# Both mixers' output projections by seven products of quadrants instead of eight, and a few vector steps of the two attentions put elsewhere

## The edit

The output projections of both mixers are made in seven-product form, in four slots of seven products each, with new functions for TensorE, ScalarE, VectorE and GpSimd. GpSimd makes the four sums of a slot's weight blocks, in the second attention one at a time behind every second unit. VectorE makes the four sums of token blocks, in the first mixer behind the merging of tiles 4 to 7, in the second at steps 23, 27, 31 and behind the last. In the first attention the rope of the last two tiles moves from ahead of the unit loop to its steps 1 and 2. In the second attention the two late norms are split into two half reciprocals and a product, at steps 3, 5, 7 and 9, 11, 13.

```diff
-        put(n + s, e + 2 * s + 2)
+        put(n + s, e + 7 * s + 7)
...
+        mix_out = v1.rearrange("p j t -> p (j t)").rearrange("p (s c t) -> p s c t", s=3, c=KC // 2)
+
+        def merged_right(name, c):
+
+            return {"P1": merged[:, c, 0:HALF], "P2": merged[:, KC // 2 + c, 0:HALF],
+                    "P3": merged[:, KC // 2 + c, HALF:], "P4": mix_out[:, 2, c], "P5": mix_out[:, 0, c],
+                    "P6": mix_out[:, 1, c], "P7": merged[:, c, HALF:]}[name]
...
+        def out_combine_pool(pool, at, n, q, steps=range(4)):
+
+            i = 16 * at + 4 * q
+            a11, a12, a21, a22 = out_blocks(n)
+            w1, w2, w4 = mixes(n, KC // 2)
+            if 0 in steps:
+                pool.wait_ge(w_loaded[n % RING], 16 * (n // RING + 1))
+                pool.tensor_tensor(w1, a21, a22, ALU.add).then_inc(o_combined, 1)
+            if 1 in steps:
+                pool.wait_ge(o_combined, i + 1)
+                pool.tensor_tensor(w2, w1, a11, ALU.subtract).then_inc(o_combined, 1)
+            if 2 in steps:
+                pool.tensor_tensor(a21, a11, a21, ALU.subtract).then_inc(o_combined, 1)
+            if 3 in steps:
+                pool.wait_ge(o_combined, i + 2)
+                pool.tensor_tensor(w4, a12, w2, ALU.subtract).then_inc(o_combined, 1)
+
+        def out_bases(q):
+
+            return 0 if q % 2 else 4
+
+        def out_mix_dve(dve, at, c, b11, b12, b21, b22, t1, t2, t4):
+
+            i = 4 * (KC // 2 * at + c)
+            dve.tensor_tensor(t1, b12, b11, ALU.subtract).then_inc(o_mixed, 1)
+            dve.wait_ge(o_mixed, i + T1_AT)
+            dve.tensor_tensor(t2, b22, t1, ALU.subtract).then_inc(o_mixed, 1)
+            dve.tensor_tensor(b12, b22, b12, ALU.subtract).then_inc(o_mixed, 1)
+            dve.wait_ge(o_mixed, i + T2_AT)
+            dve.tensor_tensor(t4, b21, t2, ALU.subtract).then_inc(o_mixed, 1)
+
+        def outputs_pe(pe, at, n0, x0, right, first):
+
+            banks = {"P1": 0, "P2": 0, "P6": 1, "P7": 2, "P4": 2, "P5": 3, "P3": 3}
+            for q in range(KC // 2):
+                n, i = n0 + q, 28 * at + 7 * q
+                for name in ("P1", "P6", "P7", "P5", "P2", "P4", "P3"):
+                    if name == "P1":
+                        slot_wait(pe, n)
+                        if q >= 2:
+                            pe.wait_ge(o_quad, i - 14 + 7)
+                    if name == "P6" and q >= 2:
+                        pe.wait_ge(o_quad, i - 14 + 1)
+                    if name in ("P7", "P5") and q >= 2:
+                        pe.wait_ge(x_ready, x0 + 2 * (q - 2) + (1 if name == "P7" else 2))
+                    if name == "P2":
+                        pe.wait_ge(o_copied, 4 * at + q + 1)
+                    if name == "P4":
+                        pe.wait_ge(o_quad, i + 4)
+                    if name == "P3":
+                        pe.wait_ge(o_quad, i + 5)
+                    if name in COMBINED_AT:
+                        pe.wait_ge(o_combined, 16 * at + 4 * q + COMBINED_AT[name])
+                    left = left_of(out_blocks(n), mixes(n, KC // 2))[name]
+                    for c in range(KC // 2):
+                        if q == 0 and name == "P1":
+                            first(c)
+                        elif q == 0:
+                            pe.wait_ge(o_mixed, 4 * (KC // 2 * at + c + 1))
+                        mm = pe.matmul(ps[:, out_bases(q) + banks[name], 0:HALF], left[:, c], right(name, c),
+                                       start=(name in ("P1", "P6", "P7", "P5") and c == 0), stop=(c == KC // 2 - 1),
+                                       skip_group_check=True)
+                    mm.then_inc(tile_done, 1)
+
+        def outputs_act(act, at, e, after):
+
+            for q in range(KC // 2):
+                act.wait_ge(tile_done, e + 7 * q + 1)
+                if q:
+                    act.wait_ge(o_quad, 28 * at + 7 * (q - 1) + 4)
+                act.activation(u2[:, 0, :], ps[:, out_bases(q), 0:HALF], ACT.Copy).then_inc(o_copied, 1)
+                if q:
+                    after(2 * q - 2)
+                    after(2 * q - 1)
+            after(KC - 2)
+            after(KC - 1)
+
+        def outputs_dve(dve, at, norm, e, factor):
+
+            u, c22 = u2[:, 0, :], u2[:, 1, :]
+            for q in range(KC // 2):
+                bank, one, two = out_bases(q), 2 * q + 1, 2 * q
+
+                def step(n):
+                    return 28 * at + 7 * q + n
+
+                def done(n):
+                    dve.wait_ge(tile_done, e + 7 * q + n)
+
+                def quadrant(tile, t, x):
+                    dst = xT[:, tile, t * HALF:(t + 1) * HALF]
+                    return dve.scalar_tensor_tensor(dst, x, factor(tile), dst, ALU.mult, ALU.add)
+
+                dve.wait_ge(o_copied, 4 * at + q + 1)
+                done(2)
+                dve.tensor_tensor(u, u, ps[:, bank + 1, 0:HALF], ALU.add).then_inc(o_quad, 1)
+                dve.wait_ge(o_quad, step(1))
+                quadrant(two, 0, u).then_inc(o_quad, 1)
+                quadrant(one, 1, u).then_inc(o_quad, 1)
+                done(3)
+                dve.tensor_tensor(c22, u, ps[:, bank + 2, 0:HALF], ALU.add).then_inc(o_quad, 1)
+                done(4)
+                dve.wait_ge(o_quad, step(4))
+                dve.tensor_tensor(c22, c22, ps[:, bank + 3, 0:HALF], ALU.add).then_inc(o_quad, 1)
+                dve.wait_ge(o_quad, step(5))
+                quadrant(two, 1, c22).then_inc(o_quad, 1)
+                done(5)
+                quadrant(one, 0, ps[:, bank, 0:HALF]).then_inc(o_quad, 1)
+                done(6)
+                quadrant(two, 0, ps[:, bank + 2, 0:HALF]).then_inc(x_ready, 1)
+                if q:
+                    add_square(dve, norm, 2 * q - 1)
+                done(7)
+                quadrant(one, 1, ps[:, bank + 3, 0:HALF]).then_inc(x_ready, 1)
+                add_square(dve, norm, 2 * q)
+            add_square(dve, norm, KC - 1)
...
-            for m in range(KC):
-                if m % 2 == 0:
-                    slot_wait(pe, n1 + 22 + m // 2)
-                if m >= 4:
-                    pe.wait_ge(x_ready, 2 * KC + m - 3)
-                gemm(ps[:, 4 + m % 4, :], n1 + 22 + m // 2, m % 2, lambda c: merged[:, c, :],
-                     first=(lambda c: pe.wait_ge(s_merge, 3 * (c + 1))) if m == 0 else None)
+            outputs_pe(pe, 0, n1 + 22, 2 * KC, merged_right, lambda c: pe.wait_ge(s_merge, 3 * (c + 1)))
...
-            act.wait_ge(m_last, 6)
-            swap_tiles(5)
...
+                if u < 2:
+                    act.wait_ge(m_last, 6)
+                    swap_tiles(5, (u,))
...
-            dve.wait_ge(m_quad, 5 * 6)
-            rope_tile(5, 0)
-            rope_tile(5, 1)
...
+                if 1 <= u <= 2:
+                    dve.wait_ge(m_quad, 5 * 6)
+                    rope_tile(5, u - 1)
...
+                if m >= KC // 2:
+                    c = m - KC // 2
+                    dve.wait_ge(s_merge, 3 * m + 3)
+                    out_mix_dve(dve, 0, c, merged[:, c, 0:HALF], merged[:, c, HALF:], merged[:, m, 0:HALF],
+                                merged[:, m, HALF:], mix_out[:, 0, c], mix_out[:, 1, c], mix_out[:, 2, c])
+            outputs_dve(dve, 0, 2, e1 + E_OUT1, lambda m: 1.0)
...
+            for q in range(KC // 2):
+                out_combine_pool(pool, 0, n1 + 22 + q, q)
...
+            def late_norm(v, step):
+
+                if step < 2:
+                    half = rbuf[v % 2][:, step * HALF:(step + 1) * HALF]
+                    dve.wait_ge(s_hroot, v + 1)
+                    dve.reciprocal(half, half).then_inc(s_hlate, 1)
+                else:
+                    dve.wait_ge(s_hlate, 3 * (v - 14) + 2)
+                    dve.tensor_tensor(qk2[:, v, :], qk2[:, v, :], rbuf[v % 2][:, :], ALU.mult).then_inc(s_hlate, 1)
+
+            def mix_heads(c):
+
+                d = KC // 2 + c
+                dve.wait_ge(s_o2, d + 1)
+                out_mix_dve(dve, 1, c, qk2[:, c, 0:HALF], qk2[:, c, HALF:], qk2[:, d, 0:HALF], qk2[:, d, HALF:],
+                            out_mix2[:, 0, c], out_mix2[:, 1, c], out_mix2[:, 2, c])
+
             for st in range(NU2 + 2):
-                if st in (3, 7):
-                    head_norm(14 if st == 3 else 15)
+                if st in (3, 5, 7, 9, 11, 13):
+                    late_norm(14 if st < 9 else 15, (st - 3) % 6 // 2)
+                if st in (23, 27, 31):
+                    mix_heads((st - 23) // 4)
...
-            residual_dve(dve, 5, e2 + E2_OUT, lambda m: m % 4, lambda m: shift_of(0, 2, m))
+            mix_heads(3)
+            outputs_dve(dve, 1, 5, e2 + E2_OUT, lambda m: shift_of(0, 2, m))
...
+                if u >= 4 and u % 2 == 0 and u < 28:
+                    k = (u - 4) // 2
+                    out_combine_pool(pool, 1, n2 + 15 + k // 4, k // 4, (k % 4,))
+            out_combine_pool(pool, 1, n2 + 18, 3)
...
```

(40 more changed lines are left out.)

## The computation

```python
D_MODEL, SEQ = 1024, 512
# first block
y_attn = dilated_mixture_attention(q, k, v) @ w_branch_attn[l]
y_pool = multiscale_pool(pz, pool_w[l], pool_scale[l]) @ w_branch_pool[l]
merged = gates[:, :, 0] * y_attn + gates[:, :, 1] * y_pool
h = h + merged @ w_out[l]
h = h + 0.5 * swiglu(rms_norm(h, ffn2_norm[l]), ...)
# second block, first layer, dsa_attention
q = rope(rms_norm_2(q, q_gain), positions)
k = rope(rms_norm_2(k, k_gain), positions)
...
p = jax.nn.softmax(s, axis=-1)
o = jnp.einsum('bqhk,bqkhd->bqhd', p.astype(v.dtype), vg)
return o.reshape(B, Q_BLOCK, D) @ w_out
# its caller
x = x + g_m * y
h = rms_norm_2(x, norm_ffn[i]) * (1.0 + sc_f) + sh_f
```

## The kernel as it stood

| what | before |
|---|---|
| median of 3 runs | 2759.67 us |
| the profiled execution's own time | 2757.85 us |
| span of that execution | 2756.0 us |
| TensorE (PE) busy | 2655.9 us, 96% |
| VectorE (DVE) busy | 1399.3 us, 51% |
| ScalarE (ACT) busy | 572.2 us, 21% |
| GpSimd (POOL) busy | 914.5 us, 33% |

### Its profile

The page is one execution under the profiler, slowest core; times in us unless marked ns, Lnnn a source line. Parts: engine busy times, 40 slices in busy tenths (PEclk is TensorE's granted clock), DMA queues, the critical chain, the costliest instruction groups (busy, mean ns, idle before and its releaser), DMA issues. The chain is left out here.

```text
span 2756.0 us, 30161 instructions
## 1 busy us (share of the span) xinstructions
PE 2655.9 (96%) x11788; PEld 2015.7 (73%) x11788; DVE 1399.3 (51%) x2258; ACT 572.2 (21%) x1070; POOL 914.5 (33%) x750
## 2 busy tenths in 40 slices
PE   8999999999999999999999899999998689999999
PEld 7888888878546888887654556888644544888888
DVE  6544412578724554424498644555562852665521
ACT  2000000332201010002335532222202511222200
POOL 5545331431303544341000223444020732344442
PEclk9999999999999999999999999999998799999999
DMA  6555422211113554422122012223322222222221
GB/s 230 167 167 166 134 84 77 77 62 62 61 61 119 168 179 157 141 85 77 46 63 75 16 33 75 91 78 107 95 67 79 73 76 89 67 87 92 85 88 58
DMA packets 248408, 262.87 MB, mean 95 GB/s; under 512 B 31864, under 2 KB 232908, under 8 KB 248140
## 3 DMA queue, kind: packets, MB, share of 16 engines
q1 hardware_dynamic: 232620, 206.77, 23.9%
q10 hardware_dynamic: 15648, 54.18, 5.7%
HBM read 253.97 MB, written 6.29 MB: 94 GB/s over the span
## 5 line engine op out<-in xcount | busy, mean ns | idle before, releaser
L625 PE MATMUL ps<-hT,ring 128*128 128x256 f32 x2816 | 654.7, 380 | 2.9 <-DVE hT L970 1.1
L625 PEld LDWEIGHTS ps<-hT,ring 128*128 128x128 f32 x2816 | 535.2, 190 | 80.1 <-issue 2.9
L625 PE MATMUL ps<-phase,ring 128*128 128x256 f32 x2112 | 498.4, 379 | 0.0
L553 POOL TENSOR_TENSOR ring<-ring 128x512 f32<-128x512 f32 (+1 forms) x124 | 158.5, 1278 | 998.4 <-DMA ring<-in_ffn_w 518.0
L625 PEld LDWEIGHTS ps<-phase,ring 128*128 128x128 f32 x2112 | 400.5, 190 | 54.0
L681 PE MATMUL ps<-phase,ring 128*128 128x256 f32 x1848 | 400.6, 379 | 1.0 <-issue 1.0
L681 PEld LDWEIGHTS ps<-phase,ring 128*128 128x128 f32 x1848 | 350.7, 190 | 48.8 <-issue 1.4
L707 DVE TENSOR_TENSOR act_t<-u,ps 128x256 f32<-128x256 f32 x176 | 73.4, 421 | 238.5 <-PE ps L625 238.3
L556 POOL TENSOR_TENSOR ring<-ring 128x512 f32<-128x512 f32 (+1 forms) x124 | 190.8, 1539 | 0.0
L558 POOL TENSOR_TENSOR ring<-ring 128x512 f32<-128x512 f32 (+1 forms) x124 | 179.6, 1448 | 0.0
L555 POOL TENSOR_TENSOR ring<-ring 128x512 f32<-128x512 f32 (+1 forms) x124 | 156.8, 1264 | 9.7
(11 more groups left out here) (356 smaller groups left out, 3324.2 us busy)
## 6 DMA issues: line engine op xcount, KB each, us to landing
ring<-in_ffn_w SPq DMA_DIRECT2D x60, 1024.0 KB, 5.3
ring<-in_ffn_w_up SPq DMA_DIRECT2D x44, 1024.0 KB, 5.1
phase<-in_ada_w ACTq DMA_DIRECT2D x64, 512.0 KB, 4.3
ring<-in_w_in SPq DMA_DIRECT2D x19, 1024.0 KB, 5.3
sq<-in_ada_w ACTq DMA_DIRECT2D x32, 512.0 KB, 4.0
ring<-in_attn_w_in SPq DMA_DIRECT2D x14, 1024.0 KB, 5.2
ring<-in_ffn_w_down SPq DMA_DIRECT2D x8, 1408.0 KB, 6.4
ring<-in_ssm_w_glu SPq DMA_DIRECT2D x8, 1024.0 KB, 6.9
```

The source lines that it names most:

```text
L553: pool.tensor_tensor(s1, a21, a22, ALU.add).then_inc(combined, 1)
L625: mm = pe.matmul(ps[:, 4 * w + bank_of[name], 0:HALF], left[:, c], right[name](c), start=(opens and c == 0), stop=(c == KC // 2 - 1), skip ...
```

## On the chip

The edit hardly moved the run time (-0.26%).

Over 20 runs each the kernel went from 2759.61 us to 2753.70 us (medians), a ratio of 0.9974 with a 95% interval of 0.9967 to 0.9982. It is faster, but by 5.9 us where 21.4 us were forecast, and it lies outside the stated range. The profiled execution has a span of 2750.8 us, 5.2 us less than before.

A forecast was written before the change was run, and what follows sets the result against it. TensorE was taken to bound the kernel wherever the change acts. The terms 13.4 - 0.5 + 8 + 0.5 summed to 21.4 us less, giving 2738 us, with a range of 2730 to 2748 us.

The forecast's parts named there:

- Output projections: Both output projections: four seven-product slots of 12.04 us make 48.2 us, so each shrinks by 6.7 us, both by 13.4 us.
- the start: Start of the output projections' products: a cost of 0.5 us allowed for the first mixer and nothing for the second.
- Rope moved into the first attention's steps: First attention, steps 1 and 2: removes TensorE's 5.9 us stop and 3.4 us of low clock; 8 of 9.3 us counted.
- Whole-tile reciprocals split into halves in the second attention: Second attention's first steps, where TensorE waits 6.5 us for VectorE: halved reciprocals should return about 4 us.
- The additions in the second attention: Token sums at three late steps, 1.7 us of VectorE each, and twelve GpSimd weight sums take back 3.5 us.
- The strongest way to a slower kernel: Second attention's 32 units stretch 0.8 us each, projections' gain is waited out: 2777 us; slower by over 0.2% given 0.03.

## Review

### Why the prediction was wrong

The forecast was 2738 us, and 2753.7 us was measured. The main cause is the order of work in the second attention: what was added between its units made it 11.1 us longer (99.65 us against 88.56 us), where the forecast had it half a microsecond shorter. With the added weight sums put behind the last unit and the token sums one step later, the same work done, the kernel took 2735.88 us.

- **Output projections, forecast 13.4 us less, and 0.5 us for the start: right.** Each went from 54.90 us of products to 48.7 or 48.9 us, and with the norm behind them the two took 6.5 and 7.2 us less. The one wait inside, at the start of the first, was 0.5 us. For the start of the second the forecast put nothing, and its products did not wait in the changed kernel, but they began 2.1 us later behind the last unit. The slow clock accounts for them: the last 8 transposes and the 14 products behind them took 5.1 us in a stretch at 0.78, and 3.0 us before the change at 1.00.
- **Rope moved into the first attention's steps, forecast 8 us: right.** TensorE's stop of 5.9 us and the clock of 0.66 behind it are gone. One wait of 0.9 us stands in their place, and the stretch is 7.6 us shorter.
- **Whole-tile reciprocals split into halves in the second attention, forecast 4 us: right in kind, a little small.** With no weight sums between the units, the first 13 units took 35.31 us in place of 40.72 us, 5.4 us less, and the clock there is 1.00 in place of 0.89 and 0.88.
- **The additions in the second attention, forecast to take back 3.5 us: this step failed.** By that gain the halves alone would have left 83.15 us (88.56 - 5.41) of attention, and with both additions moved it did take 83.57 us. It took 99.65 us: the additions cost about 16.5 us. Two sizes in it were wrong.
  - The forecast said of the twelve weight sums on GpSimd only that they might slow VectorE and hold the softmax scaling. They held up a 128x2 instruction of VectorE of 0.17 us for up to 1.31 us, on which the next exponential, and so the whole chain of the unit, depends. Without them between the units the attention was 10.2 us shorter, 0.85 us for each sum (nine of the twelve met the instruction). With them, but with that instruction on ScalarE, it was 10.0 us shorter, and the kernel took 2742.99 us. The trace of before did show the effect: the same instruction takes 0.31 us in place of 0.17 us where it meets GpSimd's scaling of 128x512, and rope products of 0.7 us take 1.5 to 2.1 us while GpSimd makes weight sums.
  - The three token sums were priced at about 1.7 us of VectorE's time. At the attention's steps 23, 27 and 31 they also stood in front of the unit's own work, waiting for a copy that ScalarE makes only at that time, 5.0 us in all. One step later, behind that copy and under an exponential, they cost almost nothing: units 21 to 31 took 26.97 us before, 33.25 us with the token sums in their place but no weight sums, and 27.40 us with the token sums a step later, also without weight sums. With this step alone mended, the kernel took 2744.01 us.
- **The clock, not in the forecast.** Behind TensorE's new waits the granted clock is 0.89, 0.82 and 0.78 in the last three stretches of the second attention, and 1.00 with the weight sums behind and the token sums later. It fell where TensorE waited more and came back where it waited less; no run moved the clock alone, and its share of the 16.5 us was not separated.
- **The strongest way to a slower kernel** in the forecast was units stretched by 0.8 us each and no gain from the projections, 2777 us. The units did stretch, by 0.35 us each on average (11.1 us over 32), but the projections kept their gain.

The 2.9 us that the two profiled executions differ by elsewhere stand in pieces of under 2 us. One is 1.7 us between the first attention's last transposes and the first projection: TensorE's waits there are the same (2.6, 0.9 and 0.7 us), but 16 products of 128x512 took 15.7 us in place of 14.0 us, and the granted clock of that stretch of 39 us is 0.96 in place of 1.00. Why the clock differs there stays open. The rest is within the spread of the 20 runs (2748.39 to 2760.06 us).

### What to carry to other kernels

In a chain of short steps across engines, as here, the price of inserted work is not its busy time against an engine's idle share: ask which instruction it will stand in front of, what it waits for itself, and what it runs beside. Put inserted work behind the last input it needs and under another engine's long instruction; here one step later, as the only change, took the kernel from 2753.7 to 2744.0 us. And before GpSimd is given elementwise work beside such a chain, look in the trace for VectorE instructions that lengthen when GpSimd is busy: here a tiny one on the critical chain waited out nearly a whole GpSimd instruction.

### What the runs showed of the hardware that was not expected

The size of a VectorE instruction does not protect it. A 128x2 scaling, 0.17 us alone, took 1.06 to 1.31 us in eight units, and 0.70 us in one, when it met a GpSimd sum of 1.27 us, and ended with it. Copies from PSUM were untouched beside such sums (0.69 us for 128x512). Elementwise sums of VectorE with two operands in SBUF were held as well: with the weight sums behind the last unit and the token sums a step later, the last token sums, 0.42 us each at the earlier steps, took 1.37 to 1.48 us beside GpSimd's sums, in this timeline:

```profile
1610.36 1.37 DVE L1160 TENSOR_TENSOR phase<-phase 128x256 f32<-128x256 f32 x1
1611.41 1.45 POOL L1141 TENSOR_TENSOR ring<-ring 128x512 f32<-128x512 f32 x1
1611.65 1.48 DVE L1161 TENSOR_TENSOR phase<-phase 128x256 f32<-128x256 f32 x1
1612.93 1.32 POOL L1144 TENSOR_TENSOR ring<-ring 128x512 f32<-128x512 f32 x1
1613.06 1.48 DVE L1163 TENSOR_TENSOR phase<-phase 128x256 f32<-128x256 f32 x1
...
1614.59 5.67 PE L1193 MATMUL ps<-phase,ring 128*128 128x256 f32 x25 [2.14 <-DVE phase L1163]
```

The last two end 0.27 and 0.29 us behind a sum of GpSimd, so the two engines take turns, and TensorE's second output product waits 2.14 us for the last of them.
